# Gather ahead of scatter on Pool, and a wait in front of a new expert's last six low halves, in the expert loop of a mixture-of-experts block

## Chip, cores and metric

One core of one Trainium2 chip (trn2). The metric is the device time of one execution in microseconds (us); lower is better.

## The reference, cut to what matters

The kernel computes one layer of a diffusion backbone: modulation vectors, an input projection, a bidirectional gated DeltaNet beside a gated spatial MLP, an output projection, and then a mixture of 32 experts of which each of the 1,024 tokens takes four. Only the experts matter here (shortened):

```
logits = h @ router_w + router_b; top_v, top_i = lax.top_k(logits, 4); gates = softmax(top_v)
# assignments sorted by expert into expert-pure blocks of rows
gu   = xblk @ w_gu[e] + b_gu[e]                       # (rows, 2048), w_gu[e] is 1024 x 2048
gate = minimum(gu[:, ::2], 7.0); up = clip(gu[:, 1::2], -7.0, 7.0)
act  = (up + 1.0) * gate * sigmoid(1.702 * gate)
yb   = act @ w_down[e] + b_down[e]                    # w_down[e] is 1024 x 1024
y    = zeros.at[tok].add(yb * gate_of_row)
```

## The kernel before

The assignments are cut into blocks of 64 rows, each with one expert; there are 82 blocks in this run. The kernel works in float16 halves: a float32 weight is multiplied by 64 and split into a high half (ScalarE, called ACT, `high_gate_up` and `high_down`, L1080 and L1086) and a low half, which is the rest (VectorE, called DVE, `low_gate_up` and `low_down`, L1587 and L1592). TensorE (PE) makes three products for each pair of tiles: high by high, high by low, low by high.

A new expert's gate and up weights are 8 chunks (GK = 8) of 1 MB, its down weights 4 chunks (DK = 4) of 1 MB; SP loads them ahead. There is one set of halves, so a chunk's halves are made for the next expert once PE is through with that chunk for the block before. All loops run over blocks with a hand-written order on each engine, tied by semaphores. Pass t of the loop does this:

- PE: `gate_up(t+1)` (384 matmuls, L2064 to L2066), `turn_y(t-1)` (8 transposes, L2091), `turn_x(t+2)` (16 transposes, L2052), `down(t)` (192 matmuls, L2081 to L2083).
- ACT: `sigmoid(t)`, `high_act(t)` (L1119), `copy_yT(t-1)` (L1124), the four high halves of the down weights if block t has a new expert, then the gate and up halves of block t+2 if that one has a new expert: FIRST (chunks 0 to 3), then `scale_y(t-1)` (L1130, L1131; it also writes the scatter's row numbers), `copy_xT(t+2)` (L1106), `name_rows(t+3)` (L1110, the gather's row numbers), then LAST (chunks 4 to 7).
- DVE: `swiglu(t)` (L1631 to L1637), the four low halves of the down weights if block t is new, then for a new block t+2 the low halves EARLY (chunks 0 and 1), `read_gate_up(t+1)` (L1624, L1625) and LATE (chunks 2 to 7).
- Pool (GpSimd): `gather(t+2)` (L751, an indirect DMA of the block's 64 rows into `xg`), `low_act(t)` (L764), `scatter(t-1)` (L758, an indirect DMA that adds 64 rows of `ysb` into `y_scratch`).

What ties them near the change: `gather(t)` waits for `turn_x(t-1)` (it writes the same `xg`) and for its row numbers; `scatter(t)` waits for `scale_y(t)`. `turn_y(t)` waits for `copy_yT(t)`, which stands on ACT behind `sigmoid(t+1)` and `high_act(t+1)`, and these wait for DVE's `swiglu(t+1)`. `scale_y(t)` waits for `turn_y(t)`, and for `scatter(t-1)` to have landed. `gate_up(t)` waits chunk by chunk for the low halves and for `copy_xT(t)`. In the traces the program's names are those of the buffers: `weights` are the halves, `hT` and part of `qkv` the loaded float32 chunks, `idx` the row numbers.

Of the kernel before, what the change touches and what calls it, by code (L numbers as in the profile page):

```python
# [41 lines left out]
GK, DK = 8, 4  # L42
# [63 lines left out]
def reached(eng, sem, t, per, j):  # L106

    if isinstance(t, int) and t * per + j <= 0:
        return
    eng.wait_ge(sem, t * per + j)  # L110


def hybrid_block(nc, x, c, ctx_in, c_ctx, w_ada, b_ada, norm_g, w_in, conv_w, a_log, dt_bias,
# [3 lines left out]
    with es:  # L117
# [3 lines left out]
        def sem(name):  # L121
            return es.enter_context(nc.semaphore(name))
# [208 lines left out]
        s_idle = sem("unread")  # L331
# [63 lines left out]
        s_xg = sem("block_rows_gathered")  # L395
# [12 lines left out]
        s_yc = sem("y_scaled_and_scatter_rows_named")  # L408
        s_ys = sem("y_added_in_dram")
        s_ix = sem("gather_rows_named")  # L410
        s_chain = sem("dve_order_in_blocks")
        s_g2 = sem("last_gate_row_done_then_copied")
        s_mixe = sem("expert_gate_halves_ready_turned_copied")
# [80 lines left out]

        E_AT, NEW_AT, N_AT = 0, NB, 2 * NB
        MINB = SEQ * TOPK // B
        FIRST, LAST = range(GK // 2), range(GK // 2, GK)
        EARLY, LATE = range(2), range(2, GK)

        @block.sync  # L500
# [137 lines left out]
        def _(pool):  # L638
# [106 lines left out]
            nlast = nprev + 1  # L745

            def gather(t):
                reached(pool, s_tx, t, 1, 0)
                pool.wait_ge(s_ix, t + 1)
                pool.sem_inc(s_idle, 1)  # L750
                pool.indirect_dma_start(out=xg[0:B, :], out_offset=None, in_=h2_d,  # L751
                                        in_offset=bass.IndirectOffsetOnAxis(ap=idx[:, 0:1], axis=0),
                                        bounds_check=SEQ + B - 1).then_inc(s_xg, 16)

            def scatter(t):
                pool.wait_ge(s_yc, t + 1)
                pool.sem_inc(s_idle, 1)
                pool.indirect_dma_start(out=y_d, out_offset=bass.IndirectOffsetOnAxis(ap=idx[:, 1:2], axis=0),  # L758
                                        in_=ysb[0:B, :], in_offset=None, bounds_check=SEQ + B - 1, oob_is_err=True,
                                        compute_op=ALU.add).then_inc(s_ys, 16)  # L760

            def low_act(t):
                pool.wait_ge(s_ah, t + 1)
                pool.tensor_tensor(al, act_n, ah, ALU.subtract).then_inc(s_al, 1)  # L764
# [4 lines left out]
            gather(1)  # L769
            gather(2)  # L770
            low_act(0)
            for i in range(2):
                pool.wait_ge(s_yin[i], 16 * (5 - 2 * i))
            with pool.Fori(1, MAXB) as t:
                with pool.If(t <= nprev):
                    gather(t + 2)
                    low_act(t)
                    scatter(t - 1)
                    pool.sem_inc(s_idle, 1)
            low_act(nlast)  # L780
            scatter(nprev)
            scatter(nlast)
# [6 lines left out]
        def _(act):  # L789
# [279 lines left out]
            nlast = nprev + 1  # L1069

            def flag(t):
                return act.value_load(meta[0:1, bass.ds(t + NEW_AT, 1)], min_val=0, max_val=1)  # L1072

            def rank_before(t):
                return act.value_load(rank_of[0:1, bass.ds(t - 1, 1)], min_val=0, max_val=NE - 1) + 1

            def high_gate_up(t, r, k):
                act.wait_ge(s_gst[k % GS], (r * 2 + (k // GS)) * 16 + 16 if k % GS + GS < GK else r * 16 + 16)
                reached(act, s_gu, t, GK, k + 1 - GK)
                act.activation(ghi[k], gstage[k % GS].rearrange("p (f b) -> p b f", b=2), ACT.Copy,  # L1080
                               scale=WSCALE).then_inc(s_ghi, 1)

            def high_down(t, r, j):
                act.wait_ge(s_dst[j], r * 16 + 16)
                reached(act, s_dn, t, DK, j + 1 - DK)
                act.activation(dhi[j], dstage[j].rearrange("p (j n) -> p j n", j=2), ACT.Copy,  # L1086
                               scale=WSCALE).then_inc(s_dhi, 1)

            def next_gate_up(t, new, part):
                with act.If(new > 0):  # L1090
                    r = rank_before(t)
                    for k in part:
                        high_gate_up(t, r, k)
                act.sem_inc(s_idle, 1)

            def next_down(t):
                with act.If(flag(t) > 0):
                    r = rank_before(t)
                    for j in range(DK):
                        high_down(t, r, j)  # L1100
                act.sem_inc(s_idle, 1)

            def copy_xT(t):
                act.wait_ge(s_tx, t + 1)
                reached(act, s_gu, t, GK, 0)
                act.activation(xT, ps[:, BX, :].bitcast(F16).rearrange("p (j k t) -> p j k t", j=2, k=KD),  # L1106
                               ACT.Copy).then_inc(s_xc, 1)

            def name_rows(t):
                act.activation(idx[:, 0:1], slots[:, bass.ds(t, 1)], ACT.Copy).then_inc(s_ix, 1)  # L1110

            def sigmoid(t):
                act.wait_ge(s_gc, t + 1)
                act.activation(sig_n, gate_n, ACT.Sigmoid, scale=ALPHA / WSCALE).then_inc(s_sig, 1)

            def high_act(t):
                act.wait_ge(s_a, t + 1)
                reached(act, s_dn, t, DK, 0)
                act.activation(ah, act_n, ACT.Copy).then_inc(s_ah, 1)  # L1119

            def copy_yT(t):
                act.wait_ge(s_dn, t * DK + DK)
                reached(act, s_ty, t, 1, 0)
                act.activation(yT, ps[:, BT, :].rearrange("p (c t) -> p c t", c=8), ACT.Copy,  # L1124
                               scale=1.0 / WSCALE).then_inc(s_yT, 1)

            def scale_y(t):
                act.wait_ge(s_ty, t + 1)
                reached(act, s_ys, t, 16, 0)
                act.activation(idx[:, 1:2], slots[:, bass.ds(t, 1)], ACT.Copy)  # L1130
                act.activation(ysb[0:B, :], ps[0:B, BY:BY + 2, :].rearrange("p b c -> p (b c)"), ACT.Copy,  # L1131
                               scale=gtab[:, bass.ds(t, 1)]).then_inc(s_yc, 1)
# [38 lines left out]
                act.wait_ge(s_yin[i], 16 * (5 - 2 * i))  # L1171
            act.wait_ge(s_gtp, 2)
            new = flag(1)
            next_gate_up(1, new, FIRST)
            copy_xT(1)
            name_rows(2)
            next_gate_up(1, new, LAST)
            sigmoid(0)
            high_act(0)
            for j in range(DK):  # L1180
                high_down(0, 0, j)
            new = flag(2)
            next_gate_up(2, new, FIRST)
            copy_xT(2)
            name_rows(3)
            next_gate_up(2, new, LAST)
            with act.Fori(1, MAXB) as t:
                with act.If(t <= nprev):
                    sigmoid(t)
                    high_act(t)  # L1190
                    copy_yT(t - 1)
                    next_down(t)
                    new = flag(t + 2)
                    next_gate_up(t + 2, new, FIRST)
                    scale_y(t - 1)
                    copy_xT(t + 2)
                    name_rows(t + 3)
                    next_gate_up(t + 2, new, LAST)
            sigmoid(nlast)
            high_act(nlast)  # L1200
            copy_yT(nprev)
# [3 lines left out]
            scale_y(nlast)  # L1205

            act.wait_ge(s_g2, 1)
            act.wait_ge(s_ys, nlast * 16 + 16)
            act.activation(g2row, ps[:, 0:2, :].rearrange("p b c -> p (b c)"), ACT.Copy).then_inc(s_g2, 1)
            for n in range(NT):  # L1210
# [5 lines left out]
        def _(dve):  # L1216
# [110 lines left out]
            for m in range(NG - G_QKV):  # L1327
# [16 lines left out]
                if 0 <= j < NQK:  # L1344
                    ct, (t0, n) = j // 3, SPANS[j % 3]
                    dve.wait_ge(s_rt, ct + 1)
                    r, t = norm[ct % 2][:, NORM0[j % 3]:NORM0[j % 3] + n], qkvT[:, ct, t0:t0 + n]
# [234 lines left out]
            def rank_before(t):  # L1582
                return dve.value_load(rank_of[0:1, bass.ds(t - 1, 1)], min_val=0, max_val=NE - 1) + 1
# [11 lines left out]
            def flag(t):  # L1595
                return dve.value_load(meta[0:1, bass.ds(t + NEW_AT, 1)], min_val=0, max_val=1)

            def next_gate_up(t, new, part):
                with dve.If(new > 0):
                    r = rank_before(t)  # L1600
                    for k in part:
                        low_gate_up(r, k)
                with dve.Else():
                    dve.wait_ge(s_glo, t * GK + part[0])
                    dve.sem_inc(s_glo, len(part))
# [37 lines left out]
            nlast = nprev + 1  # L1643
# [4 lines left out]
            new = flag(1)  # L1648
# [8 lines left out]
            new = flag(2)  # L1657
# [3 lines left out]
            with dve.Fori(1, MAXB) as t:  # L1661
                with dve.If(t <= nprev):  # L1662
                    swiglu(t)
                    next_down(t)
                    new = flag(t + 2)
                    next_gate_up(t + 2, new, EARLY)
                    read_gate_up(t + 1)
                    next_gate_up(t + 2, new, LATE)
                    dve.sem_inc(s_idle, 1)
            swiglu(nlast)  # L1670
            next_down(nlast)
# [465 lines left out]
```

## Time and profile before

| | |
|---|---|
| median of 3 runs | 3050.94 us (3049.04 to 3059.1) |
| profiled execution, its time and its span | 3050.92 us, 3049.1 us |
| mean granted clock of TensorE | 0.943 of full |
| busy: PE, PE weight loads, DVE, ACT, POOL | 87%, 75%, 58%, 50%, 25% |
| the loop over the blocks, about 1190 to 3008 us of the span | 1,818 us |

Busy time is the share of the span in which an engine's instructions ran. Matmul ends are modelled, so PE's share overstates how near it is to its peak. "Idle before" is the time an engine stood still ahead of an instruction, with what released it.

### The profile page before, as it was taken

How to read it: one execution, taken by the hardware profiler on the slowest of the kernel's cores; microseconds unless marked ns; L12 is line 12 of the kernel's file. 1: busy time of each engine (PE TensorE's matmuls, PEld its weight loads, DVE VectorE, ACT ScalarE, POOL GpSimd, SP SyncE). 2: the span in 40 equal slices, each digit the busy share in tenths (PEclk: the TensorE clock that was granted, in tenths of full speed). 3: DMA queues.
4: the chain of work that ended last, by engine and by line, in shares of the span. 5: the costliest groups of instructions: out<-in, count | busy, mean ns of one | idle time of the engine just before them, and what ended most of it. 6: DMA issues, size and time to landing. Idle time of an engine off the chain costs nothing. (4 is left out here: it accounts for less than half of the span.)

```text
span 3049.1 us, 131551 instructions
## 1 busy us (share of the span) xinstructions
PE 2661.3 (87%) x55749; PEld 2286.0 (75%) x55749; DVE 1755.8 (58%) x2083; ACT 1536.8 (50%) x1822; POOL 759.1 (25%) x571
## 2 busy tenths in 40 slices
PE   8999988989898985799979898888998998889873
PEld 2444557888788444799879897888998998889872
DVE  2353974454544466566786527877173557773784
ACT  3423534333333334565685527766163557773773
POOL 1211004454542011312232313212132112122331
PEclk9999998999999996999989999999999998999986
DMA  9400000100001226667797618978174569884794
GB/s 369 158 28 30 1 10 30 25 17 24 17 24 43 99 83 261 231 230 277 256 365 283 219 28 290 366 262 328 27 251 133 187 198 345 293 301 142 272 360 177
DMA packets 124386, 536.58 MB, mean 176 GB/s; under 512 B 12508, under 2 KB 13520, under 8 KB 91520
## 3 DMA queue, kind: packets, MB, share of 16 engines
q1 hardware_dynamic: 107104, 481.80, 42.1%
q0 software_dynamic: 14384, 47.52, 7.0%
q10 hardware_dynamic: 2832, 6.37, 0.6%
q8 instruction: 43, 0.70, 0.1%
q14 instruction: 23, 0.19, 0.0%
HBM read 496.72 MB, written 38.92 MB: 176 GB/s over the span
## 5 line engine op out<-in xcount | busy, mean ns | idle before, releaser
L2064 PE MATMUL ps<-qkv,weights 128*128 128x64 f16 x10496 | 953.6, 195 | 82.2 <-ACT qkv L1106 47.2
L2064 PEld LDWEIGHTS ps<-qkv,weights 128*128 128x128 f16 x10496 | 933.8, 99 | 93.2 <-ACT qkv L1106 49.8
L2065 PE MATMUL ps<-qkv,weights 128*128 128x64 f16 x10496 | 953.4, 194 | 8.1 <-issue 8.0
L2066 PE MATMUL ps<-qkv,weights 128*128 128x64 f16 x10496 | 953.2, 194 | 4.6 <-issue 4.6
L2065 PEld LDWEIGHTS ps<-qkv,weights 128*128 128x128 f16 x10496 | 933.8, 99 | 6.5 <-issue 6.5
L2066 PEld LDWEIGHTS ps<-qkv,weights 128*128 128x128 f16 x10496 | 933.9, 99 | 5.8 <-issue 5.8
L1587 DVE SCALAR_TENSOR_TENSOR weights<-hT,weights 128x2048 f16<-128x2048 f32 x256 | 570.3, 2287 | 147.6 <-ACT weights L1080 145.8
L1080 ACT ACTIVATE weights<-hT 128x2048 f16<-128x2048 f32 x256 | 519.2, 2089 | 57.8 <-PE ps L2066 26.8
L2081 PE MATMUL ps<-qkv,weights 128*128 128x64 f16 x5248 | 504.5, 196 | 27.4 <-DVE weights L1592 20.4
L2083 PE MATMUL ps<-qkv,weights 128*128 128x64 f16 x5248 | 503.3, 196 | 9.8 <-issue 8.9
L2082 PE MATMUL ps<-qkv,weights 128*128 128x64 f16 x5248 | 503.6, 196 | 9.5 <-issue 8.4
L2081 PEld LDWEIGHTS ps<-qkv,weights 128*128 128x128 f16 x5248 | 473.5, 100 | 37.1 <-DVE weights L1592 22.6
L2083 PEld LDWEIGHTS ps<-qkv,weights 128*128 128x128 f16 x5248 | 474.7, 100 | 14.6 <-issue 14.1
L2082 PEld LDWEIGHTS ps<-qkv,weights 128*128 128x128 f16 x5248 | 474.9, 100 | 13.0 <-issue 12.7
L758 POOL DMA_INDIRECT y_scratch<-qkv,idx x82 | 228.4, 2785 | 926.7 <-ACT qkv L1131 915.7
L1592 DVE SCALAR_TENSOR_TENSOR weights<-qkv,weights 128x2048 f16<-128x2048 f32 x128 | 284.7, 2287 | 176.5 <-ACT weights L1086 176.5
L1848 PE MATMUL ps<-weights 128*128 128x128 f32 x1920 | 245.8, 289 | 7.0 <-ACT weights L996 5.3
L1848 PEld LDWEIGHTS ps<-weights 128*128 128x128 f32 x1920 | 235.7, 200 | 14.0 <-ACT weights L996 8.7
L1086 ACT ACTIVATE weights<-qkv 128x2048 f16<-128x2048 f32 x128 | 234.3, 1899 | 18.3 <-issue 17.7
L1624 DVE TENSOR_TENSOR qkv<-ps,same 128x512 f32<-128x512 f32 x82 | 56.5, 689 | 314.4 <-PE ps L2066 263.0
L1405 DVE TENSOR_TENSOR weights<-weights,ps 128x512 f32<-128x512 f32 x120 | 82.5, 688 | 218.5 <-PE ps L1848 218.5
L764 POOL TENSOR_TENSOR qkv<-qkv 128x512 f16<-128x512 f32 x82 | 94.2, 1149 | 391.3 <-ACT qkv L1119 391.1
(357 smaller groups left out, 3992.8 us busy)
## 6 DMA issues: line engine op xcount, KB each, us to landing
hT<-in_w_gu_dram SPq DMA_DIRECT2D x256, 1024.0 KB
qkv<-in_w_down_dram SPq DMA_DIRECT2D x128, 1024.0 KB, 8.4
weights<-in_w_ada_dram SPq DMA_DIRECT2D x12, 2048.0 KB, 17.0
qkv<-in_w_in_dram SPq DMA_DIRECT2D x4, 2048.0 KB, 7.9
hT<-decay_rows SPq DMA_DIRECT2D x20, 256.0 KB, 3.5
hT<-beta_rows SPq DMA_DIRECT2D x20, 256.0 KB, 4.1
qkv<-in_x_dram ACTq DMA_DIRECT2D x8, 512.0 KB, 6.5
weights<-in_w_in_dram SPq DMA_DIRECT2D x2, 2048.0 KB, 14.9
```

The lines of the kernel that those rows point to most:

```text
L758: pool.indirect_dma_start(out=y_d, out_offset=bass.IndirectOffsetOnAxis(ap=idx[:, 1:2], axis=0), in_=ysb[0:B, :], in_offset=None, bounds_c ...
L1080: act.activation(ghi[k], gstage[k % GS].rearrange("p (f b) -> p b f", b=2), ACT.Copy, scale=WSCALE).then_inc(s_ghi, 1)
L1086: act.activation(dhi[j], dstage[j].rearrange("p (j n) -> p j n", j=2), ACT.Copy, scale=WSCALE).then_inc(s_dhi, 1)
L1587: dve.scalar_tensor_tensor(glo[k], gstage[k % GS].rearrange("p (f b) -> p b f", b=2), WSCALE, ghi[k], ALU.mult, ALU.subtract).then_inc(s_g ...
L1592: dve.scalar_tensor_tensor(dlo[j], dstage[j].rearrange("p (j n) -> p j n", j=2), WSCALE, dhi[j], ALU.mult, ALU.subtract).then_inc(s_dlo, 1)
L1848: last = pe.matmul(out[:, h, :], lhsT(h), rhs(h), start=True, stop=True)
L2064: pe.matmul(dst, ghi[k][:, b, c], xT[:, 0, k, :], start=first, stop=False, skip_group_check=True)
L2065: pe.matmul(dst, ghi[k][:, b, c], xT[:, 1, k, :], start=False, stop=False, skip_group_check=True)
L2066: last = pe.matmul(dst, glo[k][:, b, c], xT[:, 0, k, :], start=False, stop=end, skip_group_check=True)
L2081: pe.matmul(dst, dhi[j][:, i, c], ah[:, f, :], start=first, stop=False, skip_group_check=True)
L2082: pe.matmul(dst, dhi[j][:, i, c], al[:, f, :], start=False, stop=False, skip_group_check=True)
L2083: last = pe.matmul(dst, dlo[j][:, i, c], ah[:, f, :], start=False, stop=end, skip_group_check=True)
```

## The change

On Pool the gather is taken one block further in a pass and placed ahead of the scatter; a semaphore `s_pd` is increased behind both. On DVE the LATE low halves of a new expert wait for `s_pd`. On ACT the gather's row numbers are written before the gate and up halves, behind a wait for the gather before, and the high halves ahead of `scale_y` and `copy_xT` are now two (EARLY) where they were four (FIRST), with six behind them.

```
-        FIRST, LAST = range(GK // 2), range(GK // 2, GK)
         EARLY, LATE = range(2), range(2, GK)
# Pool
             low_act(0)
+            gather(3)
...
                 with pool.If(t <= nprev):
-                    gather(t + 2)
                     low_act(t)
+                    gather(t + 3)
                     scatter(t - 1)
-                    pool.sem_inc(s_idle, 1)
+                    pool.sem_inc(s_pd, 1)
# ACT (before the loop FIRST/LAST become EARLY/LATE for blocks 1 and 2 too)
                     next_down(t)
+                    act.wait_ge(s_xg, t * 16 + 48)
+                    act.sem_inc(s_idle, 1)
+                    name_rows(t + 3)
                     new = flag(t + 2)
-                    next_gate_up(t + 2, new, FIRST)
+                    next_gate_up(t + 2, new, EARLY)
                     scale_y(t - 1)
                     copy_xT(t + 2)
-                    name_rows(t + 3)
-                    next_gate_up(t + 2, new, LAST)
+                    next_gate_up(t + 2, new, LATE)
...
             act.wait_ge(s_g2, 1)
+            act.wait_ge(s_xg, nlast * 16 + 48)
+            act.sem_inc(s_idle, 1)
# DVE
-            def next_gate_up(t, new, part):
+            def next_gate_up(t, new, part, begun=None):
                 with dve.If(new > 0):
+                    if begun is not None:
+                        dve.wait_ge(s_pd, begun)
+                        dve.sem_inc(s_idle, 1)
                     r = rank_before(t)
...
-                    next_gate_up(t + 2, new, LATE)
+                    next_gate_up(t + 2, new, LATE, t)
```

## Rows read from the trace of the kernel before

**Rows 1.** What PE waited for in the loop (waits, 1200 to 3050 us): total, times, longest.
```profile
PE ps L2064 <- ACT qkv L1106: 46.0, 15, 6.5
PE ps L2052 <- DMA qkv<-h_scratch,idx: 32.6, 6, 7.9
```
**Rows 2.** Timeline of DVE in pass 6: start, duration, instructions, idle before.
```profile
1364.14 13.29 DVE L1587 SCALAR_TENSOR_TENSOR weights<-hT,weights 128x2048 f16<-128x2048 f32 x6
1377.35 0.42 DVE L1631 TENSOR_SCALAR qkv<-qkv 128x512 f32<-128x512 f32 x1
```
**Rows 3.** Timeline of ACT in pass 6.
```profile
1353.78 8.02 ACT L1080 ACTIVATE weights<-hT 128x2048 f16<-128x2048 f32 x4 [1.50 <-PE ps L2066]
...
1363.95 1.10 ACT L1131 ACTIVATE qkv<-ps,neg 64x1024 f32<-64x1024 f32 x1
1364.96 1.00 ACT L1106 ACTIVATE qkv<-ps 128x1024 f16<-128x1024 f16 x1
...
1365.95 8.12 ACT L1080 ACTIVATE weights<-hT 128x2048 f16<-128x2048 f32 x4
```
**Rows 4.** Timeline of PE in pass 7: gate_up(8) begins, turn_y(6) begins.
```profile
1370.47 0.19 PE L2064 MATMUL ps<-qkv,weights 128*128 128x64 f16 x1 [0.33 <-issue]
...
1381.67 0.28 PE L2091 MATMUL ps<-ident,qkv 128*64 128x128 f32 x1
```
**Rows 5.** Timeline of DVE in passes 21 and 22.
```profile
1691.63 0.68 DVE L1624 TENSOR_TENSOR qkv<-ps,same 128x512 f32<-128x512 f32 x1
...
1692.83 13.29 DVE L1587 SCALAR_TENSOR_TENSOR weights<-hT,weights 128x2048 f16<-128x2048 f32 x6
1706.03 0.42 DVE L1631 TENSOR_SCALAR qkv<-qkv 128x512 f32<-128x512 f32 x1
```
**Rows 6.** Timelines of PE in pass 22: turn_y, turn_x, the next gate_up.
```profile
1709.77 0.48 PE L2091 MATMUL ps<-ident,qkv 128*64 128x128 f32 x2 [2.02 <-ACT qkv L1124]
1715.86 0.36 PE L2052 MATMUL ps<-gng,qkv 64*128 64x64 f16 x4 [4.33 <-DMA qkv<-h_scratch,idx]
1724.36 0.19 PE L2064 MATMUL ps<-qkv,weights 128*128 128x64 f16 x1 [0.28 <-issue]
```
**Rows 7.** Timelines of ACT and DVE in pass 13, and DVE's low down halves of pass 15.
```profile
1499.12 8.02 ACT L1080 ACTIVATE weights<-hT 128x2048 f16<-128x2048 f32 x4 [1.47 <-PE ps L2066]
...
1506.82 13.30 DVE L1587 SCALAR_TENSOR_TENSOR weights<-hT,weights 128x2048 f16<-128x2048 f32 x6
...
1560.04 8.90 DVE L1592 SCALAR_TENSOR_TENSOR weights<-qkv,weights 128x2048 f16<-128x2048 f32 x4 [4.23 <-ACT weights L1086]
```
**Rows 8.** Timeline of ACT: the FIRST halves of pass 21, the scatter's rows of pass 22.
```profile
1683.69 8.04 ACT L1080 ACTIVATE weights<-hT 128x2048 f16<-128x2048 f32 x4
...
1715.12 0.20 ACT L1130 ACTIVATE idx<-ba 64x1 uint32 x1 [5.58 <-DMA y_scratch<-qkv,idx]
```
**Rows 9.** Timelines of Pool: indirect DMAs of passes 0, 6, 15, 21 and 25.
```profile
1237.55 14.08 POOL L751 DMA_INDIRECT qkv<-h_scratch,idx  x1 [15.73 <-ACT idx L1110]
...
1365.95 1.78 POOL L758 DMA_INDIRECT y_scratch<-qkv,idx  x1 [12.92 <-ACT qkv L1131]
...
1567.40 2.84 POOL L758 DMA_INDIRECT y_scratch<-qkv,idx  x1 [9.27 <-ACT qkv L1131]
...
1693.70 14.39 POOL L758 DMA_INDIRECT y_scratch<-qkv,idx  x1 [17.02 <-ACT qkv L1131]
1708.39 0.99 POOL L751 DMA_INDIRECT qkv<-h_scratch,idx  x1 [0.31 <-issue]
...
1758.28 1.43 POOL L758 DMA_INDIRECT y_scratch<-qkv,idx  x1 [12.94 <-ACT qkv L1131]
1760.01 0.98 POOL L751 DMA_INDIRECT qkv<-h_scratch,idx  x1 [0.30 <-issue]
```
**Rows 10.** Timelines of PE: down(15) begins; a halt inside down(25).
```profile
1564.19 0.23 PE L2081 MATMUL ps<-qkv,weights 128*128 128x64 f16 x1
...
1761.33 0.19 PE L2083 MATMUL ps<-qkv,weights 128*128 128x64 f16 x1 [0.48 <-issue]
```
**Rows 11.** A stretch of pass 22: length, PE, PEld, DVE, ACT, POOL, granted clock, DMA share, GB/s.
```profile
1715.00:1720.00 5.00, 4.14 (x77) 4.08 (x78) 0.69 (x1) 2.85 (x5) 2.46 (x2) 0.50 0.48 164
```

More of the change, by code:

```diff
@@ L410, in hybrid_block @@
         s_ix = sem("gather_rows_named")
+        s_pd = sem("gather_and_scatter_begun")
         s_chain = sem("dve_order_in_blocks")
@@ L1173, in _ @@
             new = flag(1)
-            next_gate_up(1, new, FIRST)
+            next_gate_up(1, new, EARLY)
             copy_xT(1)
             name_rows(2)
-            next_gate_up(1, new, LAST)
+            next_gate_up(1, new, LATE)
             sigmoid(0)
@@ L1182, in _ @@
             new = flag(2)
-            next_gate_up(2, new, FIRST)
+            next_gate_up(2, new, EARLY)
             copy_xT(2)
             name_rows(3)
-            next_gate_up(2, new, LAST)
+            next_gate_up(2, new, LATE)
             with act.Fori(1, MAXB) as t:
```

## Prediction

> **What bounds the kernel now.** I read the span by engine first: PE is busy for 87% of it. Then the waits, kept to the loop over the blocks, where all of the change lies, and then each engine's timeline pass by pass, since only the place of a wait says whether taking it away is worth anything.
>
> In a pass without a new expert PE goes from one product to the next and everything else is hidden. 30 passes of the loop split a new expert's gate and up chunks, and there DVE comes near to PE or passes it. They are of three kinds. (a) In 13 passes (3, 6, 9, 12, 19, 28, 36, 46, 54, 58, 64, 69, 74) DVE's other work is light and PE sets the pace: in pass 6 the six LATE halves end at 1377.4, `swiglu(7)` follows, and `turn_y(6)` starts the moment `gate_up(8)` is through [rows 2, 4]. (b) In six passes (13, 31, 37, 59, 65, 77) the pass before also took a new expert, and DVE sets the pace. (c) In 11 passes (14, 16, 21, 30, 33, 39, 48, 61, 66, 76, 78) the down halves of block t are made as well: DVE works without a break, `swiglu(t+1)` is late and `turn_y(t)` waits for it.
>
> PE's dearest waits in the loop are 46.0 us for `copy_xT` and 32.6 us for gathered rows, the latter in six passes [rows 1]. The gathers are late because of Pool: in pass 21 the scatter starts at 1693.70, just after DVE began its six LATE halves, and takes 14.39 us where 1.43 is the rule; it ends after DVE's last long instruction, and only then comes the gather, at 1708.39 [rows 5, 9]. PE stands before `turn_x` until 1715.86 [rows 6].
>
> **Part 1: the gather leads.** It takes nothing away; gather and scatter change places. In a pass of kind (c) the gather is asked for soon after `turn_x(t+2)`, while DVE makes the EARLY halves. It may be caught, but `read_gate_up` breaks the run of low halves at 1691.63, and an indirect DMA gets through there: the scatter of pass 15 began inside the last down half and was through in 2.84 us [rows 5, 9]. So the rows land some 10 us before they are wanted. What that is worth goes by what is late next:
> - Passes 21 and 48 (no new expert in the pass behind): `turn_x` starts 1.0 us after `turn_y` at 1709.77 instead of at 1715.86, 5.1 us earlier, and `gate_up(24)` at 1719.3 instead of 1724.36 [rows 6]. The scatter's landing holds `scale_y` to 1715.12, as now; with it (1.1 us) and `copy_xT` (1.0) behind it ACT is done at 1717.3, in time [rows 3, 8]. Two times 5.1: -10 us.
> - Passes 14 and 78: the next block is itself a new expert's, and `down(15)` starts at 1564.19 where its first low down half is ready at 1562.3 and its fourth at 1568.9 [rows 7, 10]. At most 1.9 us could be won; since the fourth half sets the end, I take 0.5 each: -1.
> - Passes 30 and 76: a pass of kind (b) follows, which DVE bounds; nothing.
>
> The 32.6 us of waiting are thus worth 11.
>
> **Part 2: two high halves ahead of scale_y in place of four.** Here the cost lies. In pass 6 ACT makes four high halves from 1353.78, waits for PE's `turn_y`, runs `scale_y` and `copy_xT`, and makes four more from 1365.95, one each 2.03 us. DVE starts chunk 2 at 1364.14, because its high half has long been there [rows 2, 3]. Afterwards chunk 2's high half is the first made behind `copy_xT`: it starts at 1365.9 and is ready at 1368.0. DVE starts at 1368.1, 4.0 us later, and needs its 13.29 us still (2.2 a half, slower than ACT, so it is not held again): `swiglu(7)` moves from 1377.35 to 1381.35. From `swiglu` to `turn_y` it is 3.74 us where that chain is the last to end (1706.03 to 1709.77) [rows 5, 6]. That makes 1385.1 for `turn_y(6)`, against 1381.67 now [rows 4]: 3.4 us of halt, with nothing behind it to hide in, since PE bounds these stretches. 13 times 3.4 is 44. In 12, 36, 58 and 64 a pass bound by DVE follows, which takes over the full 4.0: 2.4 more.
> - Kind (b), passes 13, 37, 59, 65: two halves from 1499.12 end at 1503.1, `scale_y` and `copy_xT` at 1505.2, chunk 2's high half at 1507.3, and `name_rows` with its wait ahead of it all adds some 0.3; DVE started at 1506.82 [rows 7]. 0.8 each: 3. In 31 and 77 the loads hold ACT back already; 0.
> - Kind (c): two halves from 1683.69 end at 1687.7, then 2.1 and 2.1: ready at 1691.9, and DVE is free at 1692.83 [rows 5, 8]. No cost. In five of them (16, 33, 39, 61, 66) ACT's later halves come sooner, as it no longer stands behind late loads: 0.4 each, -2. `copy_xT` comes 4 us earlier too, which clears most of the 46.0 us [rows 1]; but the gate and up products then wait for DVE's halves instead, so this is worth nothing more.
> - Ahead of the loop, block 2: 1.
>
> **Part 3: the wait for s_pd.** Behind it on DVE stand the six halves and `swiglu(t+1)`, and PE's `turn_y` behind that. In kind (a) the scatter starts 0.9 us after `scale_y` ends (1365.05 to 1365.95 [rows 3, 9]); adding about 1 us until DVE has read its registers gives 1367, ahead of the 1368.1 of part 2: hidden under the high half. In (b) and (c) `scale_y` is done while DVE still makes EARLY halves. The trace does not show the semaphore itself. I take it as hidden (0); if it comes only when the gather is through, it costs up to 1.8 us in each of the 11 (rival 2). The scatter of kind (c) will still start into the LATE halves and take some 14 us; only `scale_y` a pass later wants it.
>
> **Part 4: what the halts do beside.** TensorE's clock was granted at 0.50, that is 1.2 GHz for 2.4, after the halts of pass 22 [rows 11]. The 17 new or longer halts are shorter; I give half of them 1 us: +8 (0 to 2.5 each, 0 to 42). And PE halts briefly during each indirect DMA of an ordinary pass: 0.48 us idle with the gather that follows a scatter [rows 9, 10]. After the change the two come in the other order, 1.3 us apart (0.98 and the 0.30 between) where it was 1.73. In about 50 passes this may fall away (-25) or double (+25); closer together points to a little more, 0.1 each: +5.
>
> The sum: 44 + 2.4 + 3 + 1 - 11 - 2 + 8 + 5 = +50 us. The profiled execution took 3050.92 us, its span being 3049.1, and the median of the runs is 3050.94, so they need no correction: 3101 us.
>
> **A rule weighed.** The trace has a scatter of 14.39 us beside six low halves with two inputs in SBUF [rows 5, 9]. The Trainium skill, page "SBUF — State Buffer", section "Who interferes with whom", says that such a DVE instruction keeps out only a GpSimd instruction that reads SBUF, and infers that writing descriptors is not hindered by it. By that the scatter's 14 us would have another cause and part 1 would fall: about 3112. By the rows, 3101. The chance that it holds here is counted with rival 1, which gives the same time by a mechanism of its own.
>
> **The rivals.**
> 1. The gather is caught as the scatter was: in pass 0 one took 14.08 us [rows 9]. Against it: that one was asked for inside the LATE run, which nothing breaks. Part 1 falls: 3101 + 11 = 3112.
> 2. s_pd binds in kind (c): it comes once the gather is through (1691.63 + 1.0), the scatter is issued 0.9 later and DVE begins 1.1 after that, at 1694.6 against 1692.83. 11 times 1.8: +20, 3121. For it: nobody has shown that Pool's sequencer runs ahead of a caught gather; against: behind the caught scatter the gather was ready 0.31 us after it.
> 3. The halts of PE double: +20 on the sum, 3121.
> 4. The other side, faster: DVE's LATE halves are not late, because something behind them has room. It decides from the slack before `turn_y`: 1377.35 + 3.74 = 1381.1 against 1381.67, so 0.6 us [rows 2, 4, 6]. If the room were over 4 us, 50 us of parts 2 and 4 would vanish and 11 + 2 stay: 3038.
> 5. Little moves: the halts of kind (a) come to 1 us each rather than 3.4 and the clock holds: 3101 - 31 - 8 - 5 = 3057, about no change.
>
> **Chances and range.** The forecast 0.71 (on its own 3078 to 3122, by the clock and the halts of part 4), rival 1 0.06, rival 2 0.08, rival 3 0.05, rival 4 0.05, rival 5 0.05. To hold 8 in 10 the range takes in rivals 1 to 3 and part of the way to rival 5: 3070 to 3130. A difference under 0.3% (9 us) can't be told from none by a measurement of this kernel. Faster than that 0.06, within it 0.06, slower 0.88.
>
> **What the profile after would show.** Part 1: no gather wait of several us before `turn_x`; gathers of 1 to 4 us. Part 2: in kind (a) DVE's six halves start 3 us or more after `copy_xT` begins, ACT idle between its second high half and `scale_y`, and PE waiting 2 to 3.5 us before `turn_y` for `copy_yT` in 13 more passes. Part 3: `scale_y`'s end more than 1 us ahead of DVE's LATE. The prediction is wrong if those 13 halts are missing, or if the 14 us run of Pool has moved to the gather.

## The result: slower by 2.0%, 3113 us against 3052

| | before | after |
|---|---|---|
| median on one chip (8 runs each) | 3052.49 us (3047.74 to 3061.76) | 3113.20 us (3108.84 to 3118.78) |
| ratio, 95% interval | | 1.0197 (1.0182 to 1.0212) |
| span of the profiled execution | 3049.1 us | 3115.2 us |
| Pool busy | 25% | 21% |
| mean granted clock | 0.943 | 0.950 |

The forecast was 3101 us with a range of 3070 to 3130. The time lies in it, 12 us above the forecast.

Since every pass has the same few steps, the two traces can be laid over each other. I took the start of `turn_y(t)` in both, for each t, and booked the growth from one t to the next to the pass. That makes a ledger of the 66 us of span:

| passes | growth, us |
|---|---|
| (a), 13 passes | +41.4 |
| (b), 6 passes | -2.3 |
| (c), 11 passes | +10.7 |
| next after an (a), no new expert, 9 passes | +5.6 |
| next after a (b) or (c), no new expert, 12 passes | -1.1 |
| other passes in which down halves are made, 14 | +15.0 |
| all other passes, 15 | -1.5 |
| before the first `turn_y` | -1.4 |
| pass 81 and what follows it | -0.3 |

### What PE waits for

The waits of the changed kernel, 1200 to 3100 us; columns are total, times, longest.
```profile
PE ps L2099 <- ACT qkv L1125: 56.0, 31, 2.0
PE ps L2072 <- DVE weights L1592: 48.0, 60, 1.7
```
The two waits of [rows 1] are not in it: `copy_xT` is early enough and no `turn_x` waits for gathered rows any more. What stands there instead is `turn_y` behind `copy_yT`, 56.0 us in 31 places (26.2 in 15 before), and the gate and up product waiting for DVE's low halves. The dearest waits went, and the time grew all the same, since DVE is now late for another reason.

### Kind (a): DVE's last six halves start late

DVE in pass 6 of the changed kernel (start, duration, idle before).
```profile
1360.40 4.49 DVE L1592 SCALAR_TENSOR_TENSOR weights<-hT,weights 128x2048 f16<-128x2048 f32 x2 [9.27 <-ACT weights L1081]
1367.22 0.69 DVE L1632 TENSOR_TENSOR qkv<-ps,same 128x512 f32<-128x512 f32 x1 [2.32 <-PE ps L2074]
...
1372.19 13.30 DVE L1592 SCALAR_TENSOR_TENSOR weights<-hT,weights 128x2048 f16<-128x2048 f32 x6 [3.69 <-ACT weights L1081]
1385.41 0.42 DVE L1639 TENSOR_SCALAR qkv<-qkv 128x512 f32<-128x512 f32 x1
```
ACT in the same pass.
```profile
1358.27 4.07 ACT L1081 ACTIVATE weights<-hT 128x2048 f16<-128x2048 f32 x2 [1.38 <-issue]
1368.12 0.20 ACT L1131 ACTIVATE idx<-ba 64x1 uint32 x1 [5.78 <-PE ps L2099]
...
1369.24 1.01 ACT L1107 ACTIVATE qkv<-ps 128x1024 f16<-128x1024 f16 x1
1370.14 11.99 ACT L1081 ACTIVATE weights<-hT 128x2048 f16<-128x2048 f32 x6
```
In [rows 2, 3] DVE went straight from its reads into the six halves. Here it stands 3.69 us, and the one it waits for is ACT's first half behind `copy_xT`; ACT itself stood idle for 5.78 us before `scale_y`, with work at hand that its order did not let it take.

PE then waits ahead of `turn_y(6)` (idle time in brackets), where [rows 4] had none:
```profile
1389.18 1.03 PE L2099 MATMUL ps<-ident,qkv 128*64 128x128 f32 x8 [1.62 <-ACT qkv L1125]
```
From `turn_y(5)` to `turn_y(6)` the pass grew by 3.2 us, as did the 13 passes on average, so that 1.62 is not the whole of it. The gate and up product has no part in it: it takes 11.4 us here as before. The other half stands in the down product ahead of it, which takes 7.5 us where it took 6.0, with halts like this one. Behind it `gate_up(8)` begins 9.3 us after `turn_y(5)` in place of 7.9:
```profile
1371.52 0.19 PE L2089 MATMUL ps<-qkv,weights 128*128 128x64 f16 x1 [0.55 <-issue]
...
1376.19 0.19 PE L2072 MATMUL ps<-qkv,weights 128*128 128x64 f16 x1 [0.25 <-issue]
```
These are the halts beside Pool's indirect DMAs, told below. In kind (a) they cost nothing of their own, because DVE sets the length of the pass. In experiment 8, where they are nearly gone, the down product takes 6.1 us, the wait before `turn_y` is 2.0, the gate and up product takes 1.0 longer, and the 13 passes still grow by 41.7.

### Pool and the gathers

Pool in passes 6, 21 and 25 of the changed kernel.
```profile
1369.44 0.98 POOL L751 DMA_INDIRECT qkv<-h_scratch,idx  x1 [12.14 <-ACT qkv L1132]
1370.72 1.42 POOL L758 DMA_INDIRECT y_scratch<-qkv,idx  x1 [0.30 <-issue]
...
1716.02 1.58 POOL L751 DMA_INDIRECT qkv<-h_scratch,idx  x1 [12.09 <-PE ps L2060]
1717.91 2.34 POOL L758 DMA_INDIRECT y_scratch<-qkv,idx  x1 [0.30 <-issue]
...
1802.27 1.44 POOL L751 DMA_INDIRECT qkv<-h_scratch,idx  x1 [12.10 <-ACT qkv L1132]
1804.01 1.65 POOL L758 DMA_INDIRECT y_scratch<-qkv,idx  x1 [0.30 <-issue]
```
The 14.39 us scatter of [rows 9] is 2.34 us: it is issued beside the last of DVE's EARLY halves, ahead of the six LATE ones. `turn_x` follows `turn_y` at once, where [rows 6] had 6.1 us between their starts:
```profile
1737.48 1.89 PE L2099 MATMUL ps<-ident,qkv 128*64 128x128 f32 x8 [2.02 <-ACT qkv L1125]
1739.30 1.03 PE L2060 MATMUL ps<-gng,qkv 64*128 64x64 f16 x16
```

### PE's brief halts

This is the part that the forecast had too small. PE beside the two indirect DMAs of pass 25 (they start at 1802.27 and 1804.01, above), and in pass 7, where they start at 1391.73 and 1393.01:
```profile
1804.59 0.19 PE L2090 MATMUL ps<-qkv,weights 128*128 128x64 f16 x1 [0.24 <-issue]
1805.32 0.19 PE L2091 MATMUL ps<-qkv,weights 128*128 128x64 f16 x1 [0.46 <-issue]
...
1393.05 0.19 PE L2090 MATMUL ps<-qkv,weights 128*128 128x64 f16 x1 [0.20 <-issue]
1393.84 0.19 PE L2089 MATMUL ps<-qkv,weights 128*128 128x64 f16 x1 [0.55 <-issue]
1394.57 0.20 PE L2089 MATMUL ps<-qkv,weights 128*128 128x64 f16 x1 [0.48 <-issue]
```
"Issue" means that PE waited for nothing the profile shows. In pass 7 the first halt begins 1.1 us after the first DMA, in pass 25 it begins 2.1 us after it. Pass 25 needs no new expert, and it is no longer than before: its halts sum to 0.70 us, those of pass 24 in the kernel before (the one that [rows 9, 10] call 25) to 0.67, and the two DMAs start 1.74 and 1.73 us apart. What grew is found by sorting the passes by that distance:

| passes | start to start | halts in the down product, mean | its length |
|---|---|---|---|
| changed kernel, 42 | 1.3 us | 1.15 us | 7.5 us |
| changed kernel, 14 | 1.7 | 0.70 | 6.8 |
| before, 24 | 1.7 | 0.65 | 6.9 |
| before, 24 | 2.0 to 2.1 | 0.05 | 6.0 to 6.4 |
| experiment 3, 13 | 2.4 | none | 5.8 |
| experiment 6, 52 | 3.0 to 3.3 | 0.15 | 6.1 to 6.4 |
| experiment 10, 51 | 4.3 to 4.7 | 0.02 | 5.8 to 6.1 |

(Halts of 0.15 us and more are counted.) The passes that neither have a new expert's halves nor follow one of kind (a) kept their 1.7 us. Most of the 14 passes with down halves went from 2.0 or 2.1 us to 1.3 and grew by 1.1 us each, most of those after an (a) from 1.7 to 1.3 and by 0.6. The kernel before thus showed already how much the distance matters.

It is not the data of the DMAs that PE halts for. In passes 6 and 7 of the changed kernel the three halts lie at the same places, 1.1, 1.5 and 2.3 us after the gather begins, while the first packets on the queue of these DMAs come 1.7 us after it in one and 4.1 us in the other. Nor does the loading of instructions explain them: from 1240 to 3000 us the queues for it moved eight packets, and there are over 150 halts.

Summed over the down product's three lines (waits, 1240 to 3000 us), before and then after:
```profile
PE ps L2083 <- issue: 8.9, 33, 0.5
PE ps L2082 <- issue: 6.5, 16, 2.0
PE ps L2081 <- issue: 6.4, 18, 0.5
```
```profile
PE ps L2089 <- issue: 24.6, 63, 0.6
PE ps L2091 <- issue: 18.6, 49, 0.6
PE ps L2090 <- issue: 17.6, 41, 1.0
```
21.8 us have become 60.8. Of the new 39 us some 16 stand in the 13 passes of kind (a), 1.26 each, and are hidden, since PE has to wait for DVE there anyway. On the path are the ledger's 15.0 + 5.6 - 1.5 = 19, and up to 8 more: the row of 12 passes with its -1.1 holds passes 15, 22 and 49, which the early gathers made shorter by 9.2 us together, and nine others that grew by 8.0, in part by such halts. So it is 19 to 27 us.

### The profile page after: what moved, and what is told of

Its sections match the earlier page's. It is cut to its first block and busy times, and to the rows that moved or that the text cites. A ratio compares the mean times of both kernels' runs of the same rounds, so it can differ in the third digit from the quotient of the medians.

```text
span 3115.2 us, 131666 instructions
## 1 busy us (share of the span) xinstructions
PE 2676.9 (86%) x55749; PEld 2290.6 (74%) x55749; DVE 1760.7 (57%) x2083; ACT 1543.1 (50%) x1822; POOL 659.6 (21%) x572
## 5 line engine op out<-in xcount | busy, mean ns | idle before, releaser
L2091 PE MATMUL ps<-qkv,weights 128*128 128x64 f16 x5248 | 509.0, 196 | 19.9 <-issue 18.8
L2090 PE MATMUL ps<-qkv,weights 128*128 128x64 f16 x5248 | 509.5, 196 | 18.7 <-issue 18.4
L751 POOL DMA_INDIRECT qkv<-h_scratch,idx x84 | 98.2, 1169 | 753.3 <-ACT qkv L1132 534.5
```

The source lines that it names most:

```text
L2090: pe.matmul(dst, dhi[j][:, i, c], al[:, f, :], start=False, stop=False, skip_group_check=True)
L2091: last = pe.matmul(dst, dlo[j][:, i, c], ah[:, f, :], start=False, stop=end, skip_group_check=True)
```

## The experiments

All are compared with the kernel before on the same chip; it took 3050.56 us beside experiments 1 to 4, 3059.13 (3041.71 to 3074.76) beside 5 to 7 and 3051.78 beside 8 to 11, so across these groups the ratios say more than the times. The forecast's claim was that ACT's order costs 44 us, that the wait for s_pd costs nothing, and that Pool's order gives 11 and takes a little; the first four runs separate these. The next ones go after PE's halts.

### 1. The change without the wait for s_pd

```
 def next_gate_up(t, new, part, begun=None):   # DVE
     with dve.If(new > 0):
-        if begun is not None:
-            dve.wait_ge(s_pd, begun)
-            dve.sem_inc(s_idle, 1)
```


> The changed kernel without DVE's wait for s_pd ahead of its LATE halves; ACT keeps two chunks ahead of scale_y and Pool keeps gather, then scatter. Theory A (the halts of kind (a) come from chunk 2's high half, which is now made behind copy_xT): the 13 turn_y waits stay at about 1.8 us and the step to turn_y at +3.2 each, so 3113 us, within 3107 to 3119; Pool's scatter may be caught again for some 14 us in kind (c), at no cost. Rival (the wait for s_pd is what delays DVE): the 13 steps fall back to zero, 3113 - 41 = 3072 us.

Measured: 3110.49 us, ratio 1.0192 (1.0175 to 1.0209). The ledger's (a) is +41.3. PE's wait is what it was:
```profile
PE ps L2096 <- ACT qkv L1125: 56.9, 31, 2.1
```
So the wait is hidden, as part 3 had it. No scatter was caught, and no indirect DMA took over 3.3 us: with two chunks ahead of `scale_y`, Pool's scatter comes ahead of DVE's LATE halves without the wait.

### 2. The change with ACT's four and four

```
-next_gate_up(t + 2, new, EARLY)     # ACT: two chunks, scale_y, copy_xT, six
+next_gate_up(t + 2, new, FIRST)     # four chunks, scale_y, copy_xT, four
 ...                                 # the same for blocks 1 and 2
-next_gate_up(t + 2, new, LATE)
+next_gate_up(t + 2, new, LAST)
```


> The changed kernel with ACT's four chunks ahead of scale_y and four behind copy_xT as in the kernel before; DVE keeps its wait for s_pd. Theory A: in kind (a) DVE's LATE halves are held by s_pd instead, which comes about 1 us before the high half of chunk 2 did, so the step stays near +2.2 each: 3113 - 13 x 1 = 3100; in kind (c) scale_y comes 4 us later, the wait for s_pd binds there by 0 to 1.7 us in 11 passes: 3100 to 3118. Rival (ACT's order alone is the cost): 3072 us.

Measured: 3139.30 us, ratio 1.0280 (1.0258 to 1.0302), 21 us above the top of my range. (a) was +30.9, as expected; (b) was +13.4 and (c) +31.7. DVE and Pool in pass 13:
```profile
1525.65 11.10 DVE L1593 SCALAR_TENSOR_TENSOR weights<-hT,weights 128x2048 f16<-128x2048 f32 x5 [2.87 <-POOLq L781]
...
1524.92 1.42 POOL L759 DMA_INDIRECT y_scratch<-qkv,idx  x1 [7.88 <-ACT qkv L1133]
```
Four high halves in front make `scale_y` four us later, the scatter waits for `scale_y`, and DVE stands 2.87 us for the scatter. It does so in all 30 passes: 2.5 us in each of kind (a), 2.9 in (b), and 1.5 to 3.8 in the 11 of (c), where I had priced it at 0 to 1.7. The wait for s_pd and ACT's two/six order belong together: the second is the price of the first. Neither is cheap alone.

### 3. Both undone: Pool's order alone

The edits of 1 and 2 together; gather ahead of scatter and the earlier `name_rows` stay.

> Both of the above undone: what stays of the change is Pool's order (gather ahead of scatter) and the earlier name_rows. Theory A: kind (a) goes back to the kernel before (-41), PE's halts beside the closer pairs of indirect DMAs stay (some +20 by the trace of after), the gather waits stay gone (-11): 3053 + 20 - 11 = 3062 us, 3056 to 3068. Rival 1 (the swap costs nothing): 3041 us. Rival 2 (the swap makes the cost of kind (a)): 3100 us or more.

Measured: 3063.85 us, ratio 1.0046 (1.0030 to 1.0063). (a) is -3.9 in place of +41.4, the passes with down halves still +15.0, the gather waits still gone. Undoing ACT's order and the wait took some 46 us away (1.0197 less 1.0046). Pool's new order by itself is a loss of 13 us: what it wins at the gathers it loses, and more, in PE's halts. These are 46.0 us where the changed kernel has 60.8. The difference is kind (a). There the gather now starts inside the LATE halves and takes 2.1 us where the changed kernel has 0.98, so that the scatter starts 2.4 us behind it, and nothing halts (waits, 1240 to 3000 us):
```profile
PE ps L2088 <- issue: 18.2, 45, 0.9
PE ps L2089 <- issue: 14.8, 34, 0.6
PE ps L2087 <- issue: 13.0, 33, 1.7
```

### 4. ACT's two and six alone

```
-next_gate_up(t + 2, new, FIRST)     # in the kernel before, ACT only
+next_gate_up(t + 2, new, EARLY)
 ...
-next_gate_up(t + 2, new, LAST)
+next_gate_up(t + 2, new, LATE)
```


> The kernel before with one edit: ACT makes two chunks ahead of scale_y and six behind copy_xT. Pool's order, the place of name_rows and the absence of the wait for s_pd are those of before. Theory A: the 13 passes of kind (a) grow by 3.2 us each (41), the caught scatters and the late gathers stay (32.6 us of waits, six passes), PE's halts beside indirect DMAs stay at 1.1 us a pair: 3053 + 41 = 3094 us, 3088 to 3100. Rival (the cost of kind (a) needs the wait for s_pd or the swap too): 3053 us.

Measured: 3103.28 us, ratio 1.0179 (1.0161 to 1.0196). (a) is +43.8, 3.4 us a pass. DVE in pass 6 waits as it does in the changed kernel, with neither the swap nor the wait there:
```profile
1366.65 11.10 DVE L1587 SCALAR_TENSOR_TENSOR weights<-hT,weights 128x2048 f16<-128x2048 f32 x5 [3.82 <-ACT weights L1080]
```
The passes with down halves are at +0.3: the extra halts belong to Pool's order. The 9 us above my figure are (b) at +6.0 and (c) at +8.3, which I had left at nothing.

### 5. The scatter moved away from the gather

```
 low_act(t)                 # Pool; from here on ACT and DVE as in experiment 3
+scatter(t - 2)
 gather(t + 3)
-scatter(t - 1)
```


> The third kernel (Pool order alone; 3063.85 us, PE's halts beside a gather and scatter 1.3 us apart, median 1.32 us in 49 passes) with the scatter of block t-2 moved behind low_act(t) in Pool's pass t: the gather stays beside PE's down product, the scatter goes beside the gate and up product, some 7 us behind the gather. Theory H1 (PE halts where two indirect DMAs come close together): both are alone, no halts, 3064 - 49 x 1.07 = 3012 us; 3006 to 3020. Theory H2 (each indirect DMA beside the down product costs PE its own halt of about 0.4 to 0.7 us, however far the other): the gather's stays, about 3030 to 3040. Rival (the halts are not due to Pool's DMAs): 3064.

Measured: 3069.93 us, ratio 1.0027 (1.0003 to 1.0050). A miss in the total. The passes with down halves went from +15.0 to -0.1 and the ordinary ones from -0.3 to -8.7, so the halts did go, but the nine passes after an (a) went to +31.0. There two blocks follow each other closely, and `scale_y`, which reuses the scatter's rows, needs it landed. Pool, ACT and PE in pass 7:
```profile
1387.02 1.43 POOL L759 DMA_INDIRECT y_scratch<-qkv,idx  x1 [0.17 <-issue]
...
1395.90 0.20 ACT L1135 ACTIVATE idx<-ba 64x1 uint32 x1 [9.45 <-DMA y_scratch<-qkv,idx]
...
1398.08 0.24 PE L2073 MATMUL ps<-qkv,weights 128*128 128x64 f16 x1 [3.81 <-ACT qkv L1111]
```

### 6. The scatter 2.8 us behind the gather

```
 gather(t + 3)
+pool.wait_ge(s_dn, t * DK + 2)
 scatter(t - 1)
```


> The third kernel with one more wait on Pool, between gather and scatter, for the second chunk of the down product: the scatter starts some 2.8 us behind the gather in place of 1.3, and both stay beside the down product. H1 (closeness): little or no halt, 0 to 0.4 us a pair in 49 passes, 3064 - 33 to -52: 3012 to 3031. H2 (each one beside the down product costs by itself): 1.1 us a pair stays, 3058 to 3066.

Measured: 3032.19 us, ratio 0.9921 (0.9884 to 0.9958). Only this wait differs from experiment 3. The two DMAs now start 3.0 to 3.3 us apart in 52 passes, where experiment 3 has 1.3 in 25 passes, 1.7 in 15 and 2.4 in 13. The time falls by 32 us (1.2% by the ratios, 1.0% with the repetition in experiment 11). The halts of the down product's lines, 46.0 us in experiment 3, are now:
```profile
PE ps L2091 <- issue: 4.6, 28, 0.2
PE ps L2089 <- issue: 4.2, 17, 1.4
PE ps L2090 <- issue: 3.9, 10, 2.3
```

### 7. A close pair beside the gate and up product

```
 low_act(t)
-gather(t + 3)
-scatter(t - 1)
+gather(t + 2)
+scatter(t - 2)
```


> The third kernel with gather(t+2) and scatter(t-2) both behind low_act(t), one right after the other, so close together but beside the gate and up product. Read in the passes without a new expert (24 to 26, 42 to 45, 51 to 53): H1 (closeness) has the halts still there, a step of 19.8 us; H2 (the down product is what is sensitive) has them gone, a step of 18.7 us. In the six passes of kind (b) the gather comes too late for turn_x by 1 to 3 us, and ACT stands for it; the total by H2 is 3012 to 3035, by H1 3064 to 3085.

Measured: 3253.32 us, ratio 1.0649 (1.0607 to 1.0692). The total is far off: `turn_x` waited for late gathers in 27 passes, not six, for 161 us. The reading in the passes without a new expert is clear all the same: 20.2 us a pass, more than the 19.8 of experiment 3, where the forecast of the rival was 18.7. Pool and PE in pass 24:
```profile
1831.63 0.98 POOL L752 DMA_INDIRECT qkv<-h_scratch,idx  x1 [0.15 <-issue]
1832.91 1.42 POOL L759 DMA_INDIRECT y_scratch<-qkv,idx  x1 [0.30 <-issue]
...
1833.72 0.20 PE L2073 MATMUL ps<-qkv,weights 128*128 128x64 f16 x1 [0.44 <-issue]
1834.48 0.20 PE L2073 MATMUL ps<-qkv,weights 128*128 128x64 f16 x1 [0.41 <-issue]
```
The halts have moved with the pair, into the other product. It is not the down product alone that is sensitive.

### 8. The change with the spaced pair

Experiment 1 with the wait of experiment 6.

> The first experiment's kernel (the change without the wait for s_pd, 3110.5 us: gather ahead of scatter, ACT two chunks ahead of scale_y) with the scatter held to the second chunk of the down product, some 2.8 us behind the gather. If the parts add up (H1: halts of PE from the close pair, on top of ACT's order), it falls by what the same wait took from the third kernel (3063.9 to 3032.2): 3079 us, 3073 to 3090. If the two overlap (the time won falls into the new turn_y waits), 3100 or more.

Measured: 3084.41 us, ratio 1.0114 (1.0092 to 1.0136): 26 us below experiment 1 (24 by the ratios). The greater part of the 32 us adds up, so halts and ACT's order are two separate costs of the change.

### 9. The kernel before with its gather spaced

```
+pool.wait_ge(s_dn, (t - 1) * DK + 3)
 gather(t + 2)
 low_act(t)
```


> The kernel before with one edit: Pool waits for the third chunk of the down product ahead of gather(t+2), so that the gather starts some 3.7 us behind the scatter in place of 1.7. ACT's and DVE's order and the order on Pool stay. H1: the halts of before go (24 pairs x 0.82 + 31 x 0.25 = 27 us by its trace): 3026 to 3038 us; the late gathers of six passes stay. Rival (order, not distance, made the third kernel's successor faster): 3053.

Measured: 3030.55 us, ratio 0.9929 (0.9909 to 0.9950). The order on Pool is the old one, the late gathers are still there, and one wait makes the kernel 21 us faster, with the two DMAs 3.7 to 4.1 us apart in most passes in place of 1.7 to 2.1. Distance decides, not order.

### 10 and 11. The scatter 4.5 us behind, and 2.8 us once more

```
 gather(t + 3)
+pool.wait_ge(s_dn, t * DK + 3)
 scatter(t - 1)
```


> The third kernel with the scatter held to the third chunk of the down product, some 4.5 us behind the gather. If the last 0.23 to 0.28 us a scatter in the trace of the 2.8 us version come from closeness still, they go: 3032 - 15 = 3017, 3012 to 3024. If they come from the scatter alone, or the later scatter now makes scale_y wait, no change or worse: 3030 to 3040.

> The version with the scatter 2.8 us behind the gather once more, unchanged, in more rounds, since it came out faster than the kernel before by a ratio of 0.992 in rounds in which before itself spread over 33 us: if the gain is real it gives 0.989 to 0.995 again; if it was the spread, 0.997 to 1.003.

Measured: 3019.64 us, ratio 0.9898 (0.9881 to 0.9916), with 4.5 us; 3034.92 us, ratio 0.9943 (0.9926 to 0.9960), with 2.8 us again. The waits of the down product's lines at 4.5 us:
```profile
PE ps L2089 <- issue: 2.0, 3, 1.7
PE ps L2090 <- issue: 1.5, 3, 1.2
PE ps L2091 <- issue: 0.6, 3, 0.2
```
They sum to 4.1 us, with 4.3 to 4.7 us between the two DMAs in 51 passes. A pass without a new expert takes 18.8 us, after 19.8 in experiment 3 and 19.2 in experiment 6. Pool in pass 25 of this version: the second DMA now waits for PE, not for the first one.
```profile
1767.43 1.44 POOL L752 DMA_INDIRECT qkv<-h_scratch,idx  x1 [11.18 <-PE ps L2060]
1771.78 1.42 POOL L759 DMA_INDIRECT y_scratch<-qkv,idx  x1 [2.92 <-PE ps L2091]
```
This is the best version found, 1.0% faster than the kernel before and 2.9% faster than the changed one.

## Why the prediction was right, and where not

- **Part 2, kind (a): right.** 44 us were forecast; the ledger shows 41.4, and 43.8 for experiment 4. The 2.4 for the passes behind four of them falls in kind (b), which came out at -2.3 where 5.4 were forecast; the cause of that stays open. The mechanism is shown by the pair of experiments 3 and 4: with four chunks ahead the cost is gone, with two ahead it is there without the rest of the change. The 3.4 us were to be a halt before `turn_y`; only 1.62 of it stands there, and most of the rest is filled by the halts in the down product.
- **Part 3, the wait for s_pd: right.** Hidden (experiment 1: 3110.49 against 3113.20, no difference that can be told). Rival 2, in which it binds in kind (c), is out for this change, but experiment 2 shows how near it is: with `scale_y` four us later it binds in every pass of all three kinds. Against experiment 3, which differs in this wait alone, (b) and (c) are 47 us longer and (a) 35.
- **Part 1, the gathers: the mechanism right.** The waits of [rows 1] for gathered rows went and passes 22 and 49 were 3.7 and 4.6 us shorter, where I had 5.1; all told -9.2 against -11. No gather was caught (rival 1 out). Wrong was the last statement of part 3, that the scatter of kind (c) would still run into the LATE halves for 14 us: in pass 21 it comes 0.30 us behind the gather and is through in 2.34, and none takes over 3.3.
- **Part 4, halts beside the indirect DMAs: the mis-sized term.** I took 0.1 us in each of 50 passes, +5. It is 19 to 27 on the path. The ends that I gave (-25 to +25) hold nearly all of that, and the value between them was chosen without a row for a pair 1.3 us apart. The step that failed is to take one distance, 1.73 us, and one halt, 0.48, for all 50 passes. The passes that had this distance and no (a) before them kept it and did not grow. The growth came in the passes with down halves, which had stood at 2.0 to 2.1 us with next to no halt, and in those after an (a). Rival 3 happened, at about its price but in other passes, and beside the forecast's mechanism, not in place of it.
- **Part 4, the clock: wrong in sign, small.** +8 was forecast for new stretches at 0.50. Over the loop the granted clock went from 0.95 to 0.96. In the stretch that answers to [rows 11] it now stays at 1.00 (columns as there):
```profile
1742.00:1747.00 5.00, 3.65 (x115) 3.38 (x112) 0.88 (x2) 0.21 (x1) 1.98 (x2) 1.00 0.67 126
```
  The long halt of pass 22, after which the clock stood at 0.50, went with the late gather.
- **Kind (c): wrong.** -2 was forecast, +10.7 came; experiment 4 has +8.3 and experiment 3 +3.9, but the same +10.7 stands in experiment 10, whose ACT order is the old one, so ACT's order is not shown to be the cause. What roughly goes with it is ACT's wait for loaded chunks in these 11 passes: 9.6 us before, 10.5 in experiment 9 (+1.9), 19.5 in experiment 3, 21.8 in experiment 4, 23.5 in experiment 10 and 26.6 in the changed kernel. What shifts these loads was not settled.
- **The rule weighed.** The Trainium skill, page "SBUF — State Buffer", section "Who interferes with whom", infers for `tensor_tensor`, a DVE instruction that can have both inputs in SBUF, that it does not hinder the writing of descriptors. In experiment 4 nine gathers issued 0.49 us into a run of DVE's two-input halves took 9.25 to 14.33 us and ended just behind the run. For the instruction used here the traces stay against that inference, with two limits. Most are not caught: of 49 indirect DMAs in the kernel before that start inside such a run with another half still to come, 42 took under 3.6 us (in pass 6 the scatter 1.78 and the gather 1.45 [rows 2, 9]) and seven lasted as long as the run. And the row numbers of an indirect DMA lie in SBUF, so it may be its reading that is held, not the writing; no run separates the two.

The sum then, forecast and ledger: (a) 44 and 41.4; (b) 5.4 and -2.3; (c) -2 and 10.7; halts 5 and up to 27; gathers -11 and -9.2; ahead of the loop 1 and -1.4; the clock 8 and nothing that can be told. That is +50 and +66 of span; by the medians the change cost 61 us. The largest term and its mechanism were right. That the total came so near is in part luck: two terms were 22 and 13 us too low, and three others, (a) apart, were some 18 too high.

## What to carry to other kernels

Before a helper engine is reordered, find the consumer whose first item moves behind the new position, and price its delay in the passes in which the bounding engine has no slack; that term was 41 of the 66 us of span here. Where a trace shows brief "issue" halts of the bound engine behind two indirect DMAs issued back to back, sort its passes by the distance of the two before a change to it is priced, and move the two apart by a wait on that engine's progress, whatever their order. Then look for what reuses the buffer of the one delayed, as in experiment 5.

## What the runs showed of the hardware

- PE's halts follow the distance between the starts of two of Pool's indirect DMAs: 1.15 us a pair at 1.3 us, 0.65 to 0.70 at 1.7, next to none at 2.0 to 2.4. In sum, and in the mixtures of distances that the kernels have, the down product's lines halt for 46.0 us in experiment 3, 12.7 in experiment 6 and 4.1 in experiment 10. It holds in either order (0.65 before and 0.70 after at 1.7 us; experiment 9) and beside either product (experiment 7). The Trainium skill, the same section as above, says of ports in SBUF that PE never waits for anyone. Whatever path the halts take, 60.8 us of them in the changed kernel show that PE is not untouched by Pool's DMAs. The path itself was not found: the profile names no releaser, and the DMAs' own packets can come after the halts (pass 7 of the changed kernel).
- An indirect DMA of Pool can be held for as long as a run of DVE's two-input instructions lasts: 14.39 us for the scatter in pass 21 of the kernel before, issued 0.9 us into six LATE halves. In experiment 3 the scatter of the same pass, issued 1.0 us into them, took 2.56. What decides between the two was not found.
